# Expert rounds in pairs: one gather of 512 columns for two rounds, and the odd round's activations turned in halves

### Which function is being tuned?

```python
top_w, top_idx = ...            # 8 of 64 experts for each row, weights scaled
def expert_block(args):
    tok_b, w_b, e = args        # the rows of one expert, their weights
    xb = h[tok_b]
    a = xb @ exp_w1[e]          # 1024 -> 256
    g = xb @ exp_w3[e]
    return ((jax.nn.silu(a) * g) @ exp_w2[e]) * w_b[:, None]    # 256 -> 1024
routed = jax.ops.segment_sum(y_slots.reshape(n_slots, -1), slot_tok, num_segments=t)
```

### What does the change do?

Round 0 gathers for itself as before. Each even round then gathers for the next two rounds: for each of eight blocks of the model dimension, five matmuls with 512 one-hot columns fill one PSUM bank, and ScalarE copies it into the two halves of the (by then unused) weight ring. Odd rounds gather nothing; there the activations are turned in two halves, one ahead of the slot table and one between the first two products of `down`, and the slot table uses bank 1. VectorE makes the 512 columns in the odd round ahead of the gate. The loops run over pairs of rounds. In the diff, the first two functions are ScalarE's, the picks VectorE's, the rest TensorE's.

```diff
+        pair_pick = [xrows[:, 1, 2, :, :].rearrange("p k c -> p (k c)")[:, 512 * t:512 * t + 512] for t in range(2)]
+        pair_pick.append(marks[:, 2 * TP:2 * TP + 512])
...
+            def even_step(n, turned):
+                def pair_gathered(k):
+                    act.wait_ge(gather_ps, 4 * n + 5 + k)
+                    nc.scalar.activation(wr[:, :, k, :], PS[:, k % 2, :].rearrange("p (r s) -> p r s", r=2), ACT.Copy)\
+                        .then_inc(gathered_ready, 1)
...
+            def odd_step(n, turned):
+                for j in range(2):
+                    silu(n, j)
+                    act.wait_ge(hidT_ps, turned + j + 1)
+                    nc.scalar.activation(hidT[:, j, :, :].rearrange("p k s -> p (k s)"), PS[:, 4, HID * j:HID * j + HID], ACT.Copy)\
+                        .then_inc(hidT_ready, 1)
+                high_rows(n)
...
-                        picks(expert, pick, pick_ready, PAIRED)
...
+                if gathers is not None:
+                    pair_picks(gathers)
...
+            def pair_gather(k):
+                for part, t in ((0, 0), (1, 0), (0, 1), (1, 1), (0, 2)):
+                    ins = pe.matmul(PS[:, k % 2, :], xrows[:, part, t, k, :], pair_pick[t], start=(t == 0 and part == 0), stop=(t == 2))
+                ins.then_inc(gather_ps, 1)
...
+            def even_step(n, turned, picked, expert):
+                pe.wait_ge(acc_added, KD * n + 1)
+                pe.wait_ge(pick_ready, picked)
+                pair_gather(0)
+                pair_gather(1)
+                turn_hidden(n, (0, 1))
+                for k in range(2, KD):
+                    pe.wait_ge(gathered_ready, 4 * n + 3 + k)
+                    pair_gather(k)
+                pe.wait_ge(hidT_ready, turned + 1)
+                pe.wait_ge(pick_bf_ready, 3 * n + 6)
+                slot_table(expert)
+                pe.wait_ge(w2_loaded[0], 32 * (n + 1))
+                down(0, 0)
+                down(0, 1)
+                second_down(n)
+                pe.wait_ge(gathered_ready, 4 * n + 12)
+                scatter(n)
+            def odd_step(n, turned, expert, last=False):
+                xg = wr[:, 0, :, :]
+                pe.wait_ge(gathered_ready, 4 * n + 8)
+                pe.wait_ge(acc_added, KD * n - 1)
+                up(n, xg, 0, range(KD))
+                up(n, xg, 1, range(KD))
+                turn_hidden(n, (0,))
+                pe.wait_ge(acc_added, KD * n + 1)
+                if not last:
+                    pe.wait_ge(pick_bf_ready, 3 * n + 6)
+                    slot_table(expert, 1)
+                pe.wait_ge(hidT_ready, turned + 1)
+                pe.wait_ge(w2_loaded[0], 32 * (n + 1))
+                down(0, 0)
+                turn_hidden(n, (1,))
+                down(0, 1)
+                pe.wait_ge(hidT_ready, turned + 2)
+                second_down(n)
+                if not last:
+                    pe.wait_ge(slots_ready, 4 * n + 8)
+                scatter(n, last)
```

More of the change, by code:

```diff
@@ L812, in _, with gathered @@
                 nc.scalar.activation(sharedT[k], PS[:, SHARED_BANK[k % 6], 0:TOK], ACT.Copy).then_inc(shared_copied, 1)
-            def gathered(n, g):
-                act.wait_ge(gather_ps, 4 * n + g + 1)
+            def gathered(g):
+                act.wait_ge(gather_ps, g + 1)
                 nc.scalar.activation(xgT[:, 2 * g:2 * g + 2, :].rearrange("p k s -> p (k s)"), PS[:, g % 2, :], ACT.Copy)\
                     .then_inc(gathered_ready, 1)
-            gathered(0, 0)
-            gathered(0, 1)
+            gathered(0)
+            gathered(1)
             act.wait_ge(xrows_ready, 3)
@@ L824, in _, with silu @@
             nc.scalar.activation(pleT[:, 6:8, :], down_slot[3][:, 0:2 * TOK].rearrange("p (k t) -> p k t", k=2), ACT.Copy).then_inc(ple_moved, 1)
-            gathered(0, 2)
-            gathered(0, 3)
+            gathered(2)
+            gathered(3)
             nc.scalar.preload_act_table(ACT.Silu)
[L829 to L840, removed]
+            def silu(n, j):
+                act.wait_ge(up_done[j], 2 * n + 2)
+                nc.scalar.activation(act_h[:, j, :], PS[:, 2 + j, 0:HID], ACT.Silu).then_inc(silu_done, 1)
@@ new lines, in high_rows @@
+            def high_rows(n):
+                for j in range(2):
+                    for half in range(2):
+                        act.wait_ge(y_ps, 4 * n + 2 * j + half + 1)
+                        nc.scalar.activation(ysplit[:, j, 0, 512 * half:512 * half + 512], PS[:, 5 + half, :], ACT.Copy)\
+                            .then_inc(y_high, 1)
+            def even_step(n, turned):
[3 more added lines that the diff above has]
+                        .then_inc(gathered_ready, 1)
+                silu(n, 0)
+                silu(n, 1)
+                pair_gathered(0)
+                pair_gathered(1)
+                act.wait_ge(hidT_ps, turned + 1)
+                nc.scalar.activation(hidT[:, :, :, :].rearrange("p a k s -> p (a k s)"), PS[:, 4, :], ACT.Copy).then_inc(hidT_ready, 1)
+                for k in range(2, KD):
+                    pair_gathered(k)
+                high_rows(n)
@@ L868, in _ @@
             act.wait_ge(rounds_ready, 1)
             more = act.value_load(rounds_i[0:1, 0:1], min_val=0, max_val=MAX_ROUNDS - 1)
-            with act.Fori(0, more * STEPS + STEPS - 1) as i:
-                expert_step(i)
-            expert_step(more * STEPS + STEPS - 1, last=True)
+            act.wait_ge(shared_added, 1)
+            even_step(0, 0)
+            with act.Fori(0, more * (STEPS // 2) + STEPS // 2 - 1) as i:
+                odd_step(2 * i + 1, 3 * i + 1)
+                even_step(2 * i + 2, 3 * i + 3)
@@ L874, in high_gate @@
+            odd_step(more * STEPS + STEPS - 1, more * (3 * STEPS // 2) + 3 * STEPS // 2 - 2)
             def high_gate(tile, half, used=0):
@@ L1238, in picks, with pair_picks, slot_values @@
                         pos[0:k, t, ds(expert, 4)].unsqueeze(2).to_broadcast([k, 4, SLOTS]), ALU.is_equal).then_inc(signal, 1)
-            def slot_values():
+            def pair_picks(expert):
+                for t in range(3):
+                    nc.vector.tensor_tensor(
+                        pair_pick[t].rearrange("p (e s) -> p e s", s=SLOTS),
+                        iota_slot.unsqueeze(1).to_broadcast([P, 8, SLOTS]),
+                        pos[:, t, ds(expert, 8)].unsqueeze(2).to_broadcast([P, 8, SLOTS]), ALU.is_equal).then_inc(pick_ready, 1)
+            def slot_values(bank=4):
                 for e in range(2):
                     h = slice(64 * e, 64 * e + 64)
-                    ps = PS[h, 4, 0:20].rearrange("p (j f) -> p j f", j=2)
+                    ps = PS[h, bank, 0:20].rearrange("p (j f) -> p j f", j=2)
                     nc.vector.tensor_reduce(slots[h, :, 0], ps[:, :, 5 * e:5 * e + 3], AX.X, ALU.add).then_inc(slots_ready, 1)
@@ L1267, in _, with expert_step @@
             dve.wait_ge(gather_ps, 4)
-            picks(4, pick, pick_ready, PAIRED)
+            pair_picks(4)
             picks(4, pick_bf, pick_bf_ready)
             dve.wait_ge(shared_added, 3)
-            def expert_step(n, expert, last=False):
+            def expert_step(n, expert, gathers=None, last=False):
                 dve.wait_ge(slots_ready, 4 * n + 4)
@@ L1287, in expert_step @@
                         dve.wait_ge(table_ps, n + 2)
-                        slot_values()
-                        picks(expert, pick, pick_ready, PAIRED)
+                        slot_values(4 if gathers is None else 1)
                     for half in range(2):
@@ L1301, in expert_step, with two_steps @@
                     picks(expert, pick_bf, pick_bf_ready)
-            with dve.Fori(0, STEPS - 1) as i:
-                expert_step(i, 4 * i + 8)
+            def two_steps(n, expert):
+                expert_step(n, expert, expert)
+                expert_step(n + 1, expert + 4)
+            expert_step(0, 8)
+            with dve.Fori(0, STEPS // 2 - 1) as i:
+                two_steps(2 * i + 1, 8 * i + 12)
             dve.wait_ge(rounds_ready, 1)
@@ L1310, in _ @@
                 with dve.Fori(0, more) as r:
-                    dve.wait_ge(pick_ready, r * (3 * STEPS) + 3 * STEPS + 3)
+                    dve.wait_ge(pick_ready, r * (3 * STEPS // 2) + 3 * STEPS // 2 + 3)
                     dve.wait_ge(pick_bf_ready, r * (3 * STEPS) + 3 * STEPS + 3)
@@ L1318, in _ @@
                     dve.sem_inc(dve_rounds, 1)
-                    with dve.Fori(0, STEPS) as i:
-                        expert_step(r * STEPS + i + STEPS - 1, 4 * i + 4)
+                    with dve.Fori(0, STEPS // 2) as i:
+                        two_steps(r * STEPS + 2 * i + STEPS - 1, 8 * i + 4)
             expert_step(more * STEPS + STEPS - 1, None, last=True)
@@ L1657, in _, with gather @@
             pe.sem_inc(acc_added, 1)
-            def gather(n, g):
+            def pair_gather(k):
+                for part, t in ((0, 0), (1, 0), (0, 1), (1, 1), (0, 2)):
```

(97 more changed lines are left out.)

### What did one profiled run look like?

The page is one execution under the profiler, slowest core; times in us unless marked ns, Lnnn a source line. Parts: engine busy times, 40 slices in busy tenths (PEclk is TensorE's granted clock), DMA queues, the critical chain, the costliest instruction groups (busy, mean ns, idle before and its releaser), DMA issues.

```text
span 840.6 us, 13492 instructions
## 1 busy us (share of the span) xinstructions
PE 815.8 (97%) x4983; PEld 563.7 (67%) x4983; DVE 380.6 (45%) x838; ACT 271.3 (32%) x508; POOL 56.9 (7%) x64
## 2 busy tenths in 40 slices
PE   4999999999989999999999999999999999999996
PEld 4999999999969555545555655654654654654696
DVE  6534487758387523413413413413413404404585
ACT  2335557754454620220220220220220220220463
POOL 1111102100002400000000000000000000000052
PEclk9999999999999999999999999999999999999999
DMA  7596525557913289999999999999999999999201
GB/s 238 161 261 193 192 87 164 162 198 280 366 60 139 101 366 382 424 383 384 424 382 381 425 383 384 424 383 381 424 384 380 424 382 385 424 382 377 118 1 63
DMA packets 66042, 249.02 MB, mean 296 GB/s; under 512 B 5856, under 2 KB 37040, under 8 KB 41440
## 3 DMA queue, kind: packets, MB, share of 16 engines
q1 hardware_dynamic: 64848, 244.70, 74.2%
q0 software_dynamic: 1152, 3.95, 1.6%
q10 hardware_dynamic: 16, 0.02, 0.0%
HBM read 245.62 MB, written 3.03 MB: 296 GB/s over the span
## 4 chain that ended last, share of the span: by engine, by line
PE 88%; DVE 7%; DMA 2%; SPq 1%; ACT 1%; issue 0%; PEldq 0%; ACTq 0%
PE PS L1694 26%; PE PS L1420 20%; PE PS L1710 13%; PE PS L1724 9%; PE PS L1663 9%; PE PS L1817 2%; DMA weight_ring<-in_w_in_dram 1%; PE PS L1703 1%; DMA expert_ring<-in_ln_in_b_dram 1%; PE PS L1671 1%; DVE expert_ring L1374 1%; DVE xs L950 1%; PE PS L1385 1%; DVE parts L1254 1%; PE PS L1392 1%; PE PS L1812 1%
## 5 line engine op out<-in xcount | busy, mean ns | idle before, releaser
L1694 PE MATMUL PS<-expert_ring,z 128*64 128x512 f32 x1024 | 223.9, 594 | 0.0
L1420 PE MATMUL PS<-parts,split 128*128 128x320 f32 x1344 | 200.0, 310 | 1.7 <-PEq L1410 1.1
L1420 PEld LDWEIGHTS PS<-parts,split 128*128 128x128 f32 x1344 | 197.2, 188 | 3.1 <-issue 1.9
L1694 PEld LDWEIGHTS PS<-expert_ring,z 128*64 128x64 f32 x1024 | 71.9, 137 | 138.6 <-issue 138.2
L1710 PE MATMUL PS<-expert_ring,z 128*64 128x512 f32 x512 | 114.0, 596 | 0.0
L1294 DVE TENSOR_TENSOR split<-PS,split 128x512 fp32r<-128x512 f32 x64 | 44.3, 691 | 140.3 <-ACT split L846 139.8
L986 DVE TENSOR_TENSOR split<-weight_ring,split 128x512 fp32r<-128x512 f32 x106 | 76.1, 735 | 68.6 <-ACT split L656 68.5
L832 ACT ACTIVATE z<-PS 128x256 f32<-128x256 f32 x32 | 12.3, 383 | 272.9 <-PE PS L1694 272.9
L656 ACT ACTIVATE split<-weight_ring 128x512 fp32r<-128x512 f32 x112 | 69.2, 629 | 95.3 <-PE PS L1420 82.1
L1281 DVE SCALAR_TENSOR_TENSOR z<-PS,z 128x256 f32<-128x256 f32 x32 | 15.5, 484 | 182.9 <-ACT z L832 182.9
L1663 PEld LDWEIGHTS PS<-marks,parts 128*128 128x128 f32 x640 | 78.7, 191 | 14.0 <-issue 13.8
(11 more groups left out here) (237 smaller groups left out, 549.0 us busy)
## 6 DMA issues: line engine op xcount, KB each, us to landing
expert_ring<-in_exp_w_dram SPq DMA_DIRECT2D x192, 1024.0 KB, 10.1
weight_ring<-in_w_in_dram SPq DMA_DIRECT2D x36, 512.0 KB, 4.5
weight_ring<-in_w_out_dram SPq DMA_DIRECT2D x8, 512.0 KB, 4.6
expert_ring<-in_ple_w_gate_dram SPq DMA_DIRECT2D x2, 2048.0 KB, 11.9
weight_ring<-in_w_branch_b_dram SPq DMA_DIRECT2D x4, 512.0 KB, 4.2
weight_ring<-in_w_branch_a_dram SPq DMA_DIRECT2D x4, 512.0 KB, 5.2
weight_ring<-in_shared_w_dram SPq DMA_DIRECT2D x4, 512.0 KB, 7.2
xs<-in_x_prompt_dram SPq DMA_DIRECT2D x2, 512.0 KB, 4.1
```

What stands on the lines that cost most here:

```text
L1420: ins = pe.matmul(out, w[:, wp, :], xT[:, xp, k0 + k, :], start=(start and k == 0 and (wp, xp) == (0, 0)), stop=(stop and k == 3 and wp == 1))
L1694: ins = pe.matmul(PS[c, 2 + j, :], xgT[:, k, P * j + 64 * e:P * j + 64 * e + 64], w13(j, e, k), start=(k == 0), stop=(k == KD - 1))
```

### How fast was the old version?

| | |
|---|---|
| median of three runs | 842.48 us (842.07 to 842.58) |
| profiled execution, its own time | 842.49 us |
| its span in the trace | 840.6 us |
| TensorE matmul busy | 815.8 us, 97% |
| VectorE / ScalarE busy | 380.6 us, 45% / 271.3 us, 32% |
| mean from HBM and to it | 296 GB/s |
| granted TensorE clock, mean | 0.999 |

### What happened to the run time?

Slower: a run takes 0.84% more time than it did.

| | before | after |
|---|---|---|
| median | 842.28 us (4 runs) | 849.30 us (4 runs) |
| ratio of after to before | | 1.0084 (95%: 1.0072 to 1.0096) |
| profiled execution, its own time / span | 842.49 / 840.6 us | 849.32 / 847.6 us |
| TensorE matmul busy | 815.8 us | 820.8 us |
| trace: start to the end of round 0's up-projection | 302.05 us | 300.50 us |

The kernel became slower by 7.0 us. The stage with the changed rounds accounts for 6.89 us of it.

What follows compares the result with a forecast made beforehand. TensorE was taken to bound the expert rounds. From 842.5 us, 3.0 saved in the gather and 5.7 added by the odd rounds and the last round gave 845.2 us, range 841.8 to 848.5 us.

Steps and rivals of the forecast that it cites:

- the gather's saving: Gathers on TensorE: forty 512-column matmuls at 224 ns for eight pairs, 71.7 us, replace 74.7 us, saving 3.0 us.
- the odd round: Up-projection's end to scatter in odd rounds: 8.65 us against 7.91, 0.74 us more, seven times, 5.2 us.
- the last round: Last round loses the up-projection under its first turn: 0.97 us against the turn's 0.43, 0.5 us more.
- VectorE's wider one-hot columns: VectorE's wider marks were to fall into the up-projection and cost nothing.
- The transfers of the weights: Expert weight transfers during the rounds: they seemed to keep some slack; no cost was put on them.

### Why was the prediction wrong?

It had the side right and the size wrong: 2.7 us slower was forecast (845.2 us against 842.5), 7.0 us was measured (849.3 against 842.3), outside the range.

**The main cause.** TensorE bounds the expert rounds, and the change took next to nothing out of its queue in the sum and put something in. The wide gather has as many columns as two narrow ones and saves 0.60 us for each pair of rounds (9.36 against 9.96 us), about 4.2 us over seven pairs; the eighth pair gathers 256 columns for a round that does not exist and costs 4.4 us more than the narrow gather it replaced. That comes to nothing (+0.2 us). What remains is the turn in two halves: 0.88 us more in each of seven odd rounds and 0.6 us in the last, 6.8 us together. Of the 0.88 us, 0.70 are the down-projection with the second turn inside it (7.73 against 7.03 us) and 0.17 the stretch ahead of it, where TensorE waits 0.16 us for ScalarE's copy; in the last round that wait is 0.55 us. From 849.3 us, leaving the odd rounds' second turn out brought the kernel to 844.0 us; narrowing the last pair's gather alone brought it to 844.8 us.

**The step that failed, first: the gather's saving.** The prediction put a matmul of 512 columns at 224 ns, by a line through 124.5 ns at 256 columns and 149 ns at 320, and got 3.0 us saved. (That line gives 222.5 ns when it is worked out, and with it 3.5 us.) In the trace of the kernel after, the forty matmuls of a wide gather took 234 ns each in the mean. The steady part ran at 226 ns, close to the 224; but a gather has a dearer start behind the up-projection and another behind the turn (2.43 us for its first ten matmuls, 6.93 for the other thirty). Ten nanoseconds in 320 matmuls are 3.2 us, the whole saving: with the half that serves no round counted in, the gathers took 0.2 us more. The figure was nearly right for an unbroken stream and was used for a stretch with such starts in it. The Trainium skill, "TensorE: Matmul & The Clock Gate", section "Back-to-back issue gap", gives about 131 ns for sustained matmuls of 512 columns and about 216 ns for isolated ones; this trace is far from the first (226 ns) and lies a little above the second.

**Second: the odd round.** The prediction priced it from the last round of the kernel before, which turns in halves too, at 0.74 us more; it took 0.88: 1.06 us instead of 0.97 (0.92 of which were read there and 0.05 added without a reason) from the up-projection to the down-projection, and 7.73 instead of 7.68 for the latter. That is 1.0 us over seven rounds. The reason given with it names the smaller part. The prediction said that the activations' way through ScalarE loses its cover. TensorE's wait for that copy was 0.16 us in these rounds, since the slot table stands in front of it; with the first turn moved into the up-projection the wait was gone, but the round took the same 22.7 us. The larger part is the second turn in the down-projection: with it left out, the down-projection fell from 7.73 to 7.03 us. The price held the second turn as well, since it was read from a round with nearly the same order; so it came out nearly right although the sentence ahead of it gives another reason.

**Third: the last round** cost 0.6 us more, forecast 0.5.

**What held.** VectorE's wider one-hot columns cost nothing: TensorE waited for none of them. The transfers of the weights kept up with rounds of 27.6 and 36.1 us in turn as they did with 31.7 us each; with the second turn left out and the last gather narrowed together the rounds took less time than before the change (481.3 against 484.3 us), which a limit by the weights would have forbidden. They have little to spare, though: the transfers' share of two inner rounds was 0.97 before the change and 0.96 in that kernel.

Of the 4.3 us between the forecast change (+2.7) and the measured one (+7.0), some 3.2 come from the gather's term, 1.0 from the odd round's and 0.1 from the last round's. The two times themselves lie 4.1 us apart, since the median before was 842.5 us when the forecast was made and 842.3 us beside the kernel after.

### What carries over to other kernels?

Where an engine hardly waits, widening its instructions saves little if the columns stay the same: here one matmul of 512 columns took 234 ns in the mean, two of 256 took 249. Count the columns first, then what each instruction costs beyond them, and ask whether the last wide instruction has work for all of its columns. Before taking away what lies between two dependent stages, price what has to be put in its place, in that engine's own queue as well as in waits; here 0.7 us a round for small transposes between the products of a multiplication outweighed the 0.6 us that the wide gather saved for each pair. Where an existing stretch already has the new order, as the last round here, its measured length is a good price: the down-projection with the second turn took 7.68 us there before and 7.73 in the changed rounds.

### What was not expected of the hardware?

In the kernel after, two transposes between products of the down-projection cost 0.44 us from their start to the next product (530.80 to 531.24), and the multiplication around them took 0.26 us more besides (7.73 us with them, 7.03 without, less the 0.44). Four transposes inside the wide gather cost 0.38 us (557.94 to 558.32), and two followed by the slot table 0.34 us. The products use tiles of 128x64 and the transposes, the gather and the table 128x128, so that the change of tile may be what costs; that is argued and was not tried apart.

Behind the rounds TensorE idled 2.12 or 2.13 us ahead of the same twelve transposes in all six profiled executions (the kernels before and after and the four experiments). In four of them the granted clock fell there and the stretch from the last scatter to the end took 55.9 to 56.0 us; in the kernel before and in the one with the first turn inside the up-projection it did not fall, and the stretch took 54.3 us. In the windows of TensorE (us, busy, granted clock, DMA share and GB/s) of the kernel after the clock then stood at the lower level of 1.2 GHz, half of 2.4:

```profile
825.00:827.00 2.00, 0.08 (x1) 1.00 0.00 0
827.00:828.00 1.00, 0.79 (x4) 0.66 0.00 0
828.00:829.00 1.00, 1.00 (x7) 0.50 0.00 0
829.00:830.00 1.00, 1.00 (x6) 0.50 0.21 82
```

With the first turn inside the up-projection it did not fall:

```profile
827.00:828.00 1.00, 0.93 (x8) 1.00 0.00 0
828.00:829.00 1.00, 1.00 (x10) 1.00 0.00 0
829.00:830.00 1.00, 1.00 (x9) 1.00 0.62 233
```

From the first of these transposes to the last ones of the kernel are 16.11 us in the kernel after (827.21 to 843.32) and 14.52 us with the first turn inside the up-projection (827.07 to 841.59): 1.6 us for the same instructions. A difference of that size between two kernels can lie in the clock of a stretch that neither of them changed, which is why the stage's own length was used above. Why it fell in some and not in others, behind the same idle time, was not followed up.
